# Gated attentions with keys and queries carried from level to level, in alternating head pairs, with level products per head

### Which function is being tuned?

```python
def gated(q, k, v, g):                      # per head, g = log of the decay, per token and feature
    b = cumsum(g)                           # inside a chunk
    scores[t, s] = sum_d q[t, d] * k[s, d] * exp(b[t, d] - b[s, d])     # s <= t
    o = scores @ v + (q * exp(b)) @ state
    state = exp(b_last) * state + (k * exp(b_last - b)).T @ v

o_a = gated(qa * DK ** -0.5, ka, va, log_sigmoid(lra @ w_gate2 + b_gate) / 16)
o_a = rms_norm(o_a) * gla_norm_w * silu(ga)
o_b = gated(silu(qb), (1 - lb) * sigmoid(-fb), ib, logaddexp(log(lb), log1p(-lb) + log_sigmoid(fb)))
o_b = rms_norm(o_b) * hgrn_norm_w * silu(gb)
...
y = concatenate([o_a, o_b, o_c]) @ w_out     # o_c: a third mixer, untouched here
```

### Which lines change?

Decays are no longer taken from differences of a sum for each level. The projection stages build a pyramid of decay products over 1, 2, 4, ... 128 tokens (sums of logs and one exponential for GLA; products of sigmoids for HGRN). In the attention stage keys and queries are multiplied in place, level after level, by the decay of the block next to them; after the seventh level they are the keys and queries that the state needs. The two head pairs alternate, slot by slot (14 slots); each head has its own product over its own 64 rows into its own bank. The masked copies of the two top levels are plain ScalarE copies. States, outputs, norms and turnings of both pairs come after the last slot. The norm's gains move from GpSimd products to the scale of the last copy.

```diff
+def decay_levels_dve(nc, dve, m, chain, op, ready):
+    for l in range(LEVELS):
+        dve.wait_ge(chain.sem, ready)
+        src = m.decay[:, :, DECAY_AT[l]:DECAY_AT[l] + (T >> l)].rearrange("p g (n two) -> p g n two", two=2)
+        out = m.decay[:, :, DECAY_AT[l + 1]:DECAY_AT[l + 1] + (T >> (l + 1))]
+        ready = chain.mark(nc.vector.tensor_tensor(out, src[:, :, :, 0], src[:, :, :, 1], op))
+    return ready
...
 def stage_gla_projection(nc, k):
...
             run_stores_range(nc, proj, act, "act", 10, 14)
+            act.wait_ge(d.sem, LEVELS + 1)
+            nc.scalar.activation(m.decay[:, :, 0:DECAY_AT[LEVELS] + NT], m.decay[:, :, 0:DECAY_AT[LEVELS] + NT], ACT.Exp,
+                                 scale=-1.0 / GLA_TAU).then_inc(decayed, 1)
             split[k.c_ga].split_act(act, after=k.c_qka)
...
 def stage_hgrn_projection(nc, k):
...
-            a.mark(nc.scalar.activation(m.kT[:, :, :], m.t2[:, :, :], ACT.Sigmoid, scale=-1.0))
-            a.mark(nc.scalar.activation(m.t1[:, :, :], m.t2[:, :, :], ACT.Abs))
...
-            a.mark(nc.scalar.activation(m.t0[:, :, :], m.t0[:, :, :], ACT.Ln))
+            for j in range(4, 8):
+                g, half = divmod(j - 4, 2)
+                act.wait_ge(proj.done, j + 1)
+                nc.scalar.activation(m.decay[:, g, half * 512:(half + 1) * 512], proj.bank(j), ACT.Sigmoid).then_inc(forget, 1)
+                nc.scalar.activation(job_out(jobs[j]), proj.bank(j), ACT.Sigmoid, scale=-1.0).then_inc(proj.stored["act"], 1)
...
 def stage_gated_attention(...):
         @block.gpsimd
-            for g in range(2):
-                for l in range(7):
...
-                        pool.tensor_tensor(Q[rows, s % 2, hh, :].rearrange("p (n h) -> p n h", h=h),
-                                           halves(E[rows, s % 2, :], h)[:, :, 1, :], halves(m.qT[rows, g, :], h)[:, :, 1, :],
-                                           ALU.mult).then_inc(level_q, 1)
+            for g in range(2):
+                pool.tensor_tensor(qk[:, g, :], Q[:, g, :], K[:, g, :], ALU.mult).then_inc(prod, 1)
...
         @block.scalar
+            for s in range(SLOTS):
+                if s >= 2 * PICKED + 2:
+                    top(s - 2)
+                gap.store_act(act, s - 1)
...
+            store_out(0)
+            take_root(norm_parts[0][0])
+            store_out(1)
+            store_turned(0, 0)
+            store_turned(0, 1)
+            take_root(norm_parts[1][1])
+            store_turned(1, 0)
...
         @block.tensor
-                    for i in range(NT):
-                        out = bank(base(s) + i // 4).rearrange("p (h i t) -> p h i t", h=2, i=4)[:, :, i % 4, :]
-                        ins = nc.tensor.matmul(out, C[:, l % 2, i * P:(i + 1) * P], Q[:, l % 2, :, i * 64:(i + 1) * 64],
-                                               start=True, stop=True)
...
+            for s in range(SLOTS):
+                l, g = divmod(s, 2)
+                pe.wait_ge(q_step, s + 1)
+                if s >= 2:
+                    pe.wait_ge(k_step, s - 1)
...
+                for i in range(NT):
+                    tile = slice(i * P, (i + 1) * P)
+                    for hh in range(2):
+                        rows = slice(64 * hh, 64 * hh + 64)
+                        ins = nc.tensor.matmul(bank(base(s) + hh)[:, i * 64:(i + 1) * 64].rearrange("p (n h) -> p n h", h=1 << l),
+                                               K[rows, g, tile], halves(Q[rows, g, tile], 1 << l)[:, :, 1, :], start=True, stop=True)
+                ins.then_inc(score, 1)
+                gap.run_pe(pe, s)
+            turn_keys(0)
+            gap.run_pe(pe, SLOTS)
+            states_added(0)
+            turn_keys(1)
+            gap.run_pe(pe, SLOTS + 1)
+            states_added(1)
+            outputs(0)
+            outputs(1)
...
         @block.vector
+            def carry(s):
+                l, g = divmod(s, 2)
...
+                h = 1 << (l - 1)
+                step = decays(m, g, l - 1).rearrange("p (n two) -> p n two", two=2)
+                wide = lambda c: step[:, :, c:c + 1].to_broadcast([P, T // (2 * h), h])
+                right, left = halves(Q[:, g, :], h)[:, :, 1, :], halves(K[:, g, :], h)[:, :, 0, :]
+                dve.wait_ge(score, s - 1)
...
+                V.tensor_tensor(right, right, wide(0), ALU.mult).then_inc(q_step, 1)
...
+                V.tensor_tensor(left, left, wide(1), ALU.mult).then_inc(k_step, 1)
+            def pick(s):
...
+                V.copy_predicated(dst[:, :, :, 1, :], mask, src).then_inc(picked, 1)
...
+            for s in range(SLOTS + 2):
+                carry(s)
+                if s in (1, 2):
+                    diagonal(s - 1)
+                if 2 <= s < 2 * PICKED + 2:
+                    pick(s - 2)
...
+            for g in range(2):
+                states(g)
+            for g in range(2):
+                for part in norm_parts[g]:
+                    norm(part)
```

More of the change, by code:

```diff
@@ L227, in stage_input @@
     k.gate_row = k.place("gate_row", [P, D], 212)
-    k.lra_w, k.gate2, k.gla_gain = k.place("lra_w", [P, KB, RANK], 220), k.place("gate2_w", [RANK, 256], 7), k.place("gla_gain", [P, P], 6)
+    k.lra_w, k.gate2 = k.place("lra_w", [P, KB, RANK], 220), k.place("gate2_w", [RANK, 256], 7)
+    k.norm_gains = k.small[:, 250:252]
     k.gla_vec_in = k.kept_sem("gla_vec_in")
@@ L288, in _ @@
             act.dma_start(k.small[:, 64:66], k.b_gla_gate[0].rearrange("(k p) -> p k", p=P), allow_slow_non_contiguous=True).then_inc(k.gla_vec_in, 16)
-            act.dma_start(k.gla_gain[:, :], k.gla_norm_w[0].partition_broadcast(P)).then_inc(k.gla_vec_in, 16)
+            act.dma_start(k.norm_gains[:, 0:1], k.gla_norm_w[0].rearrange("(p o) -> p o", o=1), allow_slow_non_contiguous=True).then_inc(k.gla_vec_in, 16)
+            for half in range(2):
+                act.dma_start(k.norm_gains[64 * half:64 * half + 64, 1:2], k.hgrn_norm_w[0].rearrange("(p o) -> p o", o=1),
+                              allow_slow_non_contiguous=True).then_inc(k.gla_vec_in, 16)
             for h in range(2):
@@ L473, in __init__, with jobs_until, run_pe @@
             k.w.freed[job["chunk"]] = (self.done, j + 1)
[L475 to L480, removed]
+    def jobs_until(self, slot):
+        return sum(n for at, n in self.plan.items() if at <= slot) * self.unit // KB
+    def run_pe(self, pe, slot):
+        for _ in range(self.plan.get(slot, 0)):
             j, first = divmod(self.units * self.unit, KB)
@@ L491, in run_pe, with store_act @@
             self.units += 1
-    def store_act(self, act, g, st):
-        for j in range(self.kept, self.jobs_until(g, st)):
+    def store_act(self, act, slot):
+        for j in range(self.kept, self.jobs_until(slot)):
             job = self.jobs[j]
@@ L636, in run_stores, with decays @@
         store(nc, job_out(job), proj.bank(j)[:, 0:width], job["how"]).then_inc(proj.stored[who], 1)
+LEVELS = 7
+DECAY_W = 2 * T
+DECAY_AT = [2 * T - (2 * T >> l) for l in range(LEVELS + 1)]
+def decays(m, g, l):
+    return m.decay[:, g, DECAY_AT[l]:DECAY_AT[l] + (T >> l)]
+def decay_levels_dve(nc, dve, m, chain, op, ready):
[5 more added lines that the diff above has]
+    return ready
 class Mixer:
@@ L799, in stage_hgrn_projection @@
     for g in range(2):
-        jobs += feature_jobs(k.c_qfb, 256 + g * P, m.t2[:, g, :], "copy", "dve")
+        jobs += feature_jobs(k.c_qfb, 256 + g * P, m.kT[:, g, :], "sigmoid", "act")
     jobs += token_jobs(k.c_igb, 0, 256, lambda i: m.v[:, i, :])
@@ L862, in _ @@
[L862 to L866, removed]
+            dve.wait_ge(vec_in, 16)
+            bounds.mark(nc.vector.tensor_tensor(tot, lg, lg, ALU.subtract))
+            dve.wait_ge(exped, 1)
+            bounds.mark(nc.vector.reciprocal(tot, ex))
+            dve.wait_ge(bounds.sem, 2)
@@ new lines, in _ @@
+            bounds.mark(nc.vector.tensor_tensor(pr, ex, tot, ALU.mult))
+            dve.wait_ge(bounds.sem, 3)
+            bounds.mark(nc.vector.tensor_tensor(lb, pr, pr, ALU.subtract))
+            dve.wait_ge(bounds.sem, 4)
+            bounds.mark(nc.vector.tensor_scalar(om, lb, -1.0, 1.0, ALU.mult, ALU.add))
+            split[k.c_igb].split_dve(dve)
+            run_stores_range(nc, proj, dve, "dve", 0, 16)
+            dve.wait_ge(forget, 4)
+            dve.wait_ge(proj.stored["act"], 8)
@@ L867, in _ @@
+            dve.wait_ge(bounds.sem, 5)
             for g in range(2):
[L868 to L871, removed]
+                d.mark(nc.vector.tensor_scalar(m.decay[:, g, 0:T], m.decay[:, g, 0:T], om[:, g:g + 1], lb[:, g:g + 1], ALU.mult, ALU.add))
@@ L888, in gla_gates @@
     m = k.gla
-    jobs = [dict(chunk=k.c_ga, part=0, kind="tokens", tile=i, col=256 * g, width=256,
+    jobs = [dict(chunk=k.c_ga, part=0, kind="tokens", tile=i, col=256 * g, width=256, how="silu",
                  dest=lambda i, g=g: m.g[:, i, 256 * g:256 * g + 256]) for g in range(2) for i in range(NT)]
[L891 to L894, removed]
```

(199 more changed lines are left out.)

372 lines of the change are left out of this document (75 added, 297 removed).

### Where does the old version spend its time?

The page is one execution under the profiler, slowest core; times in us unless marked ns, Lnnn a source line. Parts: engine busy times, 40 slices in busy tenths (PEclk is TensorE's granted clock), DMA queues, the critical chain, the costliest instruction groups (busy, mean ns, idle before and its releaser), DMA issues. The chain is left out here.

```text
span 1380.2 us, 16805 instructions; the slowest of 8 cores (1350.9 to 1380.2 us)
## 1 busy us (share of the span) xinstructions
PE 1150.3 (83%) x6450; PEld 936.8 (68%) x6450; DVE 716.8 (52%) x1362; ACT 464.6 (34%) x949; POOL 255.3 (18%) x251
## 2 busy tenths in 40 slices
PE   0589988887997887989889999978896798657997
PEld 0447778876896766955557788874475668647963
DVE  0761277763247795156994764365789542103310
ACT  0750421533543234133551231213576241103210
POOL 2000044640005452210482221120000000001100
PEclk9899989888999988989999788888997898667879
DMA  9701000012100001054003100470011110985762
GB/s 271 220 2 36 26 0 1 1 60 64 62 1 1 1 1 61 1 169 148 1 1 79 47 17 16 123 199 16 1 61 62 61 61 23 298 170 123 244 220 85
DMA packets 93864, 104.74 MB, mean 76 GB/s; under 512 B 34108, under 2 KB 60284, under 8 KB 93784
## 3 DMA queue, kind: packets, MB, share of 16 engines
q1 hardware_dynamic: 62120, 102.00, 23.6%
q10 hardware_dynamic: 31600, 1.66, 1.6%
q0 software_dynamic: 64, 0.02, 0.0%
HBM read 103.02 MB, written 0.64 MB: 75 GB/s over the span
## 5 line engine op out<-in xcount | busy, mean ns | idle before, releaser
L448 PE MATMUL banks<-chunk_hi,h_hi_at 128*128 128x256 f32 (+1 forms) x384 | 120.4, 314 | 5.4 <-DVE chunk_lo L546 2.5
L2696 PE MATMUL banks<-ffn_inT,weights_at 128*128 128x130 f32 x704 | 97.7, 314 | 29.6 <-DVE ffn_conv L2709 24.4
L449 PE MATMUL banks<-chunk_lo,h_hi_at 128*128 128x256 f32 (+1 forms) x384 | 118.1, 308 | 0.0
L450 PE MATMUL banks<-chunk_hi,h_lo 128*128 128x256 f32 (+1 forms) x384 | 117.8, 307 | 0.0
L2696 PEld LDWEIGHTS banks<-ffn_inT,weights_at 128*128 128x128 f32 x704 | 97.3, 228 | 30.0 <-issue 30.0
L448 PE MATMUL banks<-h_hi_at,chunk_hi 128*128 128x512 f32 x224 | 91.2, 407 | 7.9 <-DVE chunk_lo L546 5.8
L449 PE MATMUL banks<-h_lo,chunk_hi 128*128 128x512 f32 x224 | 89.4, 399 | 0.0
L450 PE MATMUL banks<-h_hi_at,chunk_lo 128*128 128x512 f32 x224 | 89.0, 397 | 0.0
L448 PEld LDWEIGHTS banks<-chunk_hi,h_hi_at 128*128 128x128 f32 x384 | 76.6, 199 | 11.1 <-issue 3.6
L449 PEld LDWEIGHTS banks<-chunk_lo,h_hi_at 128*128 128x128 f32 x384 | 76.5, 199 | 2.4
L450 PEld LDWEIGHTS banks<-chunk_hi,h_lo 128*128 128x128 f32 x384 | 76.1, 198 | 2.6
(11 more groups left out here) (494 smaller groups left out, 2606.6 us busy)
## 6 DMA issues: line engine op xcount, KB each, us to landing
weights_at<-in_w_in SPq DMA_DIRECT2D x13, 2048.0 KB, 11.8
weights_at<-in_w_up SPq DMA_DIRECT2D x22, 1024.0 KB, 10.3
ada_weights<-in_w_ada SPq DMA_DIRECT2D x4, 2048.0 KB, 28.5
weights_at<-in_w_out SPq DMA_DIRECT2D x4, 2048.0 KB, 20.8
weights_at<-in_w_down SPq DMA_DIRECT2D x4, 2048.0 KB, 8.5
x_tiles<-in_x SPq DMA_DIRECT2D x2, 2048.0 KB, 13.7
ada_gate_weights<-in_w_ada SPq DMA_DIRECT2D x2, 2048.0 KB, 16.7
x_ring<-in_x SPq DMA_DIRECT2D x8, 512.0 KB, 3.3
```

The costliest lines, as they stand in the source:

```text
L448: nc.tensor.matmul(out, a_hi, b_hi, start=start, stop=False)
L449: nc.tensor.matmul(out, a_hi, b_lo, start=False, stop=False)
L450: return nc.tensor.matmul(out, a_lo, b_hi, start=False, stop=stop)
L2696: ins = nc.tensor.matmul(bank(n), w[:, b, c0:c0 + P], k.hnT[:, b, :], start=(b == 0), stop=(b == KB - 1))
```

### How fast was the old version?

| | |
|---|---|
| time, median of 3 runs | 1375.57 us (1357.27 to 1376.4) |
| span of the profiled execution | 1380.2 us (slowest of 8 cores; others from 1350.9) |
| TensorE busy, whole span | 1150.3 us, 83% |
| VectorE busy | 716.8 us, 52% |
| ScalarE busy | 464.6 us, 34% |
| GpSimd busy | 255.3 us, 18% |
| GLA projection, 75 to 182 us | TensorE busy 104.6, VectorE 39.3, ScalarE 32.7 us |
| GLA attention, 182 to 323 us | granted clock 0.81 to 0.87 |
| HGRN projection, 323 to 418 us | TensorE busy 91.8, VectorE 30.6, ScalarE 38.0 us |
| HGRN attention, 418 to 545 us | TensorE busy 102.8, VectorE 98.0, ScalarE 41.6, GpSimd 62.1 us of 127 |
| all after 640 us | 740 us, TensorE busy 630.2 us |

### Did it help?

Run time went down by 3.7%.

The changed kernel takes 1320.74 us (median of 4 runs, 1311.78 to 1333.21) beside 1375.99 us before: a ratio of 0.9625, 95% interval 0.9531 to 0.972. The profiled execution has a span of 1317.7 us on its slowest core.

The account below looks back on a forecast made before the run. VectorE and TensorE trading slots bound the attention stages, which act in turn. GLA 66 + 52 + 6 = 124 against 141, HGRN 112 against 127, projections 4 less and 4 more: about 32 us less, 1342 us, 80% range 1308 to 1380.

Parts of the forecast that it names:

- the two engines hand each of the 14 slots of a stage to each other: GLA level loop before the change: VectorE and TensorE pass every slot between them, some 6.9 us for each of 14.
- the loop would take 66 us: GLA level loop after the change: 4.7 us a slot, about 66 us where it took 100.
- the products of two heads on 64 rows each overlap: Level products: overlapping, 16 cost about 1.88 us a slot; otherwise 3.8, adding 53 us, about 1392; slower by over 2%: 0.10.
- the tail would grow to 52 us in the GLA stage and 40 in HGRN: Work after the level loop, both pairs' states and outputs: GLA 52 us of tail where 23 were exposed, HGRN 40.
- the denser work might give a little back in clock: Granted clock of 0.81 to 0.87 before: denser work may give a little back; no size given.
- HGRN projection, 4 us less: HGRN projection stage: dropped ScalarE passes are worth 4 us.
- GLA projection, 4 us more: GLA projection stage: a wide exponential ahead of a weight split costs about 4 us.

### Why was the prediction right, and where a term was off?

The main cause of the gain: before, TensorE ran out of filler work (a projection's products between the level products) at 9 of the 28 level slots and stood waiting for VectorE's level keys, 13.4 us in the GLA stage and 18.3 in the HGRN stage of the profiled core, and behind such a pause it ran at half clock, so that eight products took up to 3.78 us instead of 1.95. After, VectorE owes a slot two in-place products of 0.69 us, and TensorE works through the GLA loop without a pause and through the HGRN loop with one of 0.8 us. In the GLA attention of that core TensorE's idle time fell from 25 to 7 us and its busy time from 116 to 105; its mean granted clock is 0.95 instead of 0.83. Over the stretch from the GLA attention to the third mixer's, the kernel before takes 366.0 us. It loses 27.3 us when only GpSimd's level queries are cut to nothing, 17.7 when only the differences and exponentials of the decays are, and 40.2 when both are; TensorE's waits for the level keys fall with it, from 32.8 us (both stages, mean of the cores) to 13.5, 18.8 and 8.0. The changed kernel, which still does all the arithmetic, loses 52.2.

- **That the two engines hand each of the 14 slots of a stage to each other, at some 6.9 us a slot.** This reading of the kernel before was an average and not a step of every slot: slots without a wait took 4.66 us in the GLA stage, less than the 5.00 of today, and the rest was four pauses, the half clock behind them, and the first pair's states and outputs. The level loop ran 112 us (191.8 to 303.6), not about 100; that figure enters no sum.
- **That the loop would take 66 us.** Right: on the profiled core the GLA products run from 194.0 to 260.8 us. TensorE's side of it was sized well: a slot every 5.0 us (2.0 of products and 3.0 of gap work) where 4.7 were predicted. VectorE's was sized too large: 4.1 us a slot, from keys at 1.05 us and copies at 2.1; measured are two products of 0.69 us and a copy of 1.25 to 2.47. The 1.05 us was the price beside GpSimd: alone a difference or a level key takes 0.69 us, and while GpSimd multiplied a difference took up to 2.9 us. It made no difference, since TensorE bounds the loop. The Trainium skill (SBUF — State Buffer, Who interferes with whom) says that a VectorE instruction with two SBUF inputs contends with a GpSimd instruction that reads SBUF, and that the order of issue decides which of the two blocks; by that rule, the trace agrees: 678 to 2879 ns with the queries, 684 to 695 ns without.
- **That the products of two heads on 64 rows each overlap**, the condition whose failure would have made the kernel slower. Right, and needed: with the same products ordered head by head a slot's products take 3.4 us instead of 2.0, and the kernel is at 1.0077 of the time before. In the order of today two matmuls, one of each half of the rows, start 0.007 us apart every 0.112 us; head by head mostly one starts in that time. The Trainium skill (TensorE: Matmul & The Clock Gate, The mechanism) states that a weight load overlaps running products only where the row group differs. The trace does not bear out the "only": head by head, a load of 201.83 to 202.01 us still lies inside the product before it on the same rows (201.77 to 202.04, an end that is modelled). For that case about 1392 us were predicted, 16 more than before; measured is a ratio that makes it 11 more. The products alone cost less than the 53 us predicted (28 times 1.4 us, 39), and falls of the clock that the prediction did not have cost most of the rest of the 59.8 us by which the stretch grew.
- **That the tail would grow to 52 us in the GLA stage and 40 in HGRN.** This term was mis-sized, and it is why the gain was put at 32 us and is about 52. The GLA tail measures 37 us (260.7 to 297.7), the HGRN tail about 31 (466.7 to 497.7). Up to the first output it takes 11.8 us, not 19: the state sums take 1.97 us a pair, where the prediction took 3.3 from a row in a stretch where the clock was half; the two pairs' state chains of VectorE, 4.9 us each, partly lie under gap work and the first outputs. ScalarE's squares and copies take 6.9 us for the first pair and 8.4 for the second (274.1 to 289.4 us in all), not 12 each: a square and the read of its accumulator overlap in the timeline, 0.25 us for both, so their busy times must not be added. The norm and turning behind them take the 8 us predicted.
- **That the denser work might give a little back in clock.** Nothing stood in the sum for it, and the clock is a good part of the gain: fewer pauses, more clock. Before, eight products behind a pause of 3.6 us took 3.78 us instead of 1.95, at a granted clock of 0.50; after, the clock stays at 1.00 from 203 us to the end of the GLA loop. An estimate from the rows of the GLA stage: products, state sums and gap work at half clock cost 13 us before (four slots' products 6.4 us above 1.95 each, two state sums 1.7 each above 1.97, four stretches of gap work 0.8 to 1.0 each above 3.1) and 3 after.
- **HGRN projection, 4 us less.** Not seen: on the profiled core it took 95.7 us before (323.4 to 419.2) and 95.7 after (297.7 to 393.4); TensorE was busy 91.8 of 95 us in it before, so the dropped ScalarE passes had little to give. **GLA projection, 4 us more.** Not seen either: from its first product to the GLA attention it is 111.4 us before and 111.5 after (mean of the cores), although an exponential of 3.6 us now stands ahead of a weight split. The stretch does start 3.0 us later, but 2.9 of that lie ahead of the projection; what makes them is open. That the two terms cancelled in the sum, as they do in the measurement at nothing each, was luck.

What of the 52 us the structure brings, beyond the short chain, is known in part: with the pairs in turn instead of alternating, 9.9 us are lost. How much the moving of the state chains out of the loop is worth was not tried by itself. Nor was GpSimd's part split for certain: no engine waited for its queries in the trace of the kernel before, while VectorE's differences and level keys took 93.6 us beside them and 60.8 without; with GpSimd kept busy on products that nobody waits for they took 77.8 us, and the stretch came to 346.9 us, between 338.7 and 366.0.

### What carries over to other kernels?

Count what an engine owes a slot between one product and the next, not its busy time, and look which slots wait at all: 9 of 28 did here, and shortening the chain below the filler work removed their pauses and the half clock behind them. An engine for which nobody waits can still cost time: GpSimd's queries cost 27 us of the stretch, and the trace shows them slowing VectorE. Small products on disjoint halves of the rows had to alternate in program order to pay: apart, 16 of them took 3.4 us, alternating 2.0, and 8 padded ones 1.95. Take durations from rows whose stretch has the clock that the new code will have, and do not add rows that overlap; a state sum at half clock, a VectorE row beside a busy GpSimd, and squares added to their accumulator reads all made terms too large.

### What did the runs show of the hardware that was not expected?

- With all products of one head before those of the other, the granted clock fell from 1.00 to 0.50 for some 3 us at 224, 245 and 266 us on core 0, although TensorE had no wait in the loop (around 224 us it was busy 1.50 of each 1.50 us): 1.2 instead of 2.4 GHz without a pause. With the same products alternating between the halves it stayed at 1.00 from 203 us to the end of the loop. Why it fell is open.
- Going from 64-row to 128-row products and back costs time: in the changed kernel the next matmul starts 0.20 and 0.21 us after the last one at the two turns of a slot (218.8 and 221.8 us on core 0), in the kernel before, with 128 rows on both sides, 0.03 and 0.12 us. A slot of 24 gap matmuls without a wait takes 5.00 us instead of 4.66.
- A masked copy of 128x1024 elements from PSUM takes 2.43 to 2.47 us at levels 0 and 1 (runs of 1 and 2 elements) and 1.25 to 1.33 us from level 2 on, with the same number of elements.
